# A decoder layer on eight cores: the first norm of groups 4 to 8 from rows of x loaded transposed

**Profile.** How to read it: one execution, slowest core, us unless ns; L and a number is a source line. 1 busy time by engine, 2 the same in 40 slices (tenths; PEclk the granted TensorE clock), 3 DMA queues, 4 the chain that set the end, 5 groups by cost and what they waited for, 6 DMA issues and landing times.

```text
span 2108.3 us, 39365 instructions; the slowest of 8 cores (2096.0 to 2108.3 us)
## 1 busy us (share of the span) xinstructions
PE 1978.8 (94%) x12220; PEld 1000.6 (47%) x12448; DVE 1101.7 (52%) x2184; ACT 969.8 (46%) x2117; POOL 148.3 (7%) x246
## 2 busy tenths in 40 slices
PE   5886999999999999999999999999999999999998
PEld 2443454544555445554445445444455444554443
DVE  5456356563556535455565636564455635455434
ACT  3344453445454365553533354443654446544312
POOL 1000000010000000000000000000000000000000
PEclk9999999999999999999999999999999999999999
DMA  8989689984687623336343633445233542334342
GB/s 169 216 134 196 205 142 186 216 246 132 164 188 183 224 81 131 128 125 221 121 151 142 236 113 131 135 164 193 100 112 140 205 159 88 121 104 171 117 148 113
DMA packets 90945, 329.44 MB, mean 156 GB/s; under 512 B 7968, under 2 KB 49024, under 8 KB 62464
## 3 DMA queue, kind: packets, MB, share of 16 engines
q0 software_dynamic: 71232, 240.92, 42.6%
q1 hardware_dynamic: 19520, 85.98, 11.6%
HBM read 320.05 MB, written 50.33 MB: 176 GB/s over the span
## 4 chain that ended last, share of the span: by engine, by line
PE 78%; DVE 6%; ACT 5%; issue 5%; DMA 4%; another core or an unknown queue 1%; ACTq 0%; DVEq 0%; SPq 0%; POOL 0%; POOLq 0%
PE pbank L972 20%; PE pbank L964 19%; PE pbank L791 9%; PE pbank L831 5%; PE pbank L928 5%; PE pbank L795 4%; PE pbank L938 4%; PE pbank L956 3%; PE pbank L841 3%; PE pbank L785 2%; DMA sb_wsl<-w_out 2%; ACT sb_xn L997 1%; DMA sb_wsl<-w_xqT 1%; DMA sb_wsl<-w_xkv 1%; DVE sb_hAC L1167 1%
## 5 line engine op out<-in xcount | busy, mean ns | idle before, releaser
L1043 ACT ACTIVATE sb_PT<-pbank 128x512 bf16<-128x512 f32 (+3 forms) x640 | 328.1, 532 | 437.5 <-DVE pbank L1224 324.3
L964 PE MATMUL pbank<-sb_hAC,sb_wsl 128*128 128x512 bf16 (+2 forms) x2023 | 441.7, 361 | 7.8 <-DVE sb_S_f L1268 1.6
L1316 DVE SCALAR_TENSOR_TENSOR sb_x<-pbank,sb_stat,sb_x 128x512 f32<-128x512 f32 x256 | 191.4, 749 | 162.0 <-PE pbank L972 158.9
L1328 DVE TENSOR_TENSOR sb_big<-sb_rtmp 128x512 bf16<-128x512 bf16 x256 | 108.8, 425 | 314.0 <-ACT sb_rtmp L1110 313.2
L964 PEld LDWEIGHTS pbank<-sb_hAC,sb_wsl 128*128 128x128 bf16 x2088 | 185.0, 98 | 184.1 <-issue 10.0
L972 PE MATMUL pbank<-sb_wsl,sb_big 128*128 128x512 bf16 x1119 | 259.3, 379 | 1.7
L1110 ACT ACTIVATE sb_rtmp<-pbank 128x512 bf16<-128x512 f32 x256 | 152.3, 596 | 189.5 <-PE pbank L964 184.0
L791 PE MATMUL pbank<-sb_hAC,sb_wsl 128*128 128x512 bf16 x998 | 230.5, 384 | 9.4 <-DVE sb_hAC L1167 3.3
L972 PE MATMUL pbank<-sb_kmT,sb_big 128*128 128x512 bf16 x867 | 208.0, 381 | 10.0 <-DVE sb_big L1328 8.5
L831 PE MATMUL pbank<-sb_QTx,sb_KTx 73*128 73x512 bf16 (+1 forms) x576 | 197.0, 352 | 5.2 <-ACT sb_PT L1043 2.7
L841 PEld LDWEIGHTS pbank<-sb_VA,sb_PT 128*128 128x128 bf16 x2176 | 142.0, 98 | 104.2 <-issue 14.3
(11 more groups left out here) (179 smaller groups left out, 2152.3 us busy)
## 6 DMA issues: line engine op xcount, KB each, us to landing
sb_wsl<-wcopy POOLq DMA_DIRECT2D x139, 1024.0 KB, 5.4
sb_kmT<-wcopy POOLq DMA_DIRECT2D x49, 1024.0 KB, 5.2
wcopy<-sb_wsl SPq DMA_DIRECT2D x20, 1024.0 KB, 9.7
out<-sb_x SPq DMA_DIRECT2D x32, 512.0 KB, 7.0
sb_x<-x SPq DMA_DIRECT2D x28, 512.0 KB, 9.2
sb_xt<-x SPq DMA_DIRECT2D x26, 512.0 KB, 5.8
sb_wsl<-w_up POOLq DMA_DIRECT2D x12, 1024.0 KB, 16.8
sb_wsl<-w_down POOLq DMA_DIRECT2D x8, 1024.0 KB, 16.1
```

The costliest lines, as they stand in the source:

```text
L964: i = e.matmul(bank[:, c0:c1], wk[:, k, cb * 128:(cb + 1) * 128], hAC[:, HC, k, c0:c1], start=k == 0, stop=k == 7)
L1043: e.activation(PT[:, j.n % 4, j.c:512], bank[:, j.c:512], AF.Exp).then_inc(S["ex.act"], 1)
L1316: e.scalar_tensor_tensor(xs, bank[:, :], stat[:, r2:r2 + 1], xs, ALU.mult, ALU.add).then_inc(S["dn.dve"], 1)
```

**Timings so far.**

| What | us |
|---|---|
| Time, median of 3 runs (lowest, highest) | 2113.61 (2111.88, 2115.05) |
| The profiled execution's own time | 2109.96 |
| Its span on the slowest core (all cores 2096.0 to 2108.3) | 2108.3 |
| PE busy (TensorE matmul) | 1978.8 (94%) |
| DVE busy (VectorE) | 1101.7 (52%) |
| ACT busy (ScalarE) | 969.8 (46%) |
| Chain that ended last: PE 78%, DVE 6%, ACT 5%, issue 5%, DMA 4% | |

**Computes.**

```python
def rms_norm(x, g):
    xf = x.astype(jnp.float32)
    y = xf * lax.rsqrt(jnp.mean(xf * xf, axis=-1, keepdims=True) + EPS)
    return (y * g.astype(jnp.float32)).astype(x.dtype)

h = rms_norm(x, norm_mix)                       # the first norm
proj = h @ w_in                                 # 1024 x 3088
qa, ka, va, qg, kg, vg, glr, rg = jnp.split(proj, offsets, axis=-1)
o_a = moba_attention(qa, ka, va, rp_table)      # 8 heads, own block and top 3 past blocks of 256
o_g = rms_norm(gla_chunked(qg, kg, vg, log_a), g_norm) * jax.nn.silu(rg)   # 4 heads
x = x + jnp.concatenate([o_a, o_g], axis=-1) @ w_out
x = x + cross_attention(rms_norm(x, norm_xattn), mem)
x = x + jnp.square(jax.nn.relu(rms_norm(x, norm_mlp) @ w_up)) @ w_down
out = rms_norm(x, norm_final)
```

**Patch.** For groups 3 to 7, counted from 0, the kernel gets x a second time as an input, transposed on the host (`xT`, 1024 x 2048 for each sequence, float32). GpSimd's DMA queue loads a group's 8 x 128 x 512 of it into `hAC[:, HA]`, converting to bf16, behind the slab load that takes the place of the last slab of w_in (`rest_end`). The four tiles of x are still loaded as rows into `xt`, only for their sums of squares: ScalarE squares them in place (`xq`) and takes all four reciprocal roots at once (`xr`). Four float32 matmuls (`xb`), each with one column of roots broadcast over 128 as weights and the identity as the moving side, put the roots of 512 tokens on all partitions in one bank, and ScalarE copies it to `rbc`. VectorE then scales `hAC[:, HA]` in place, one 128x512 piece at a time, by gain and root (`xh`, eight of them). The eight transposes a tile, their evictions and the scaling of the tiles go away for these groups; `linear` yields 8 times a tile instead of 10 there. Groups 0 to 2 are as before.

```diff
@@ -69,9 +69,10 @@
         self.known = {}
         self.uses = {}
         self.tile_use = {}
-        self.x_last = 0
+        self.x_first = self.x_last = 0
...
@@ -196,7 +197,7 @@
             j.at = 16 * (loads + 1)
             j.xn = last
             P.tile_use[buf] = (loads + 1, j.n + 1)
-            P.x_last = P.tile_use.get("xt", (0, 0))[1]
+            P.x_first, P.x_last = P.tile_use.get("xt", (0, 0))
...
+        turned = norms and i > 1
+
+        def scaled(n):
+            if turned:
+                for k in range(2 * n, 2 * n + 2):
+                    P.add("xh", s=(i + 1) // NG, g=(i + 1) % NG, c=k)
...
+            if turned:
+                P.add("xq", s=(i + 1) // NG, g=(i + 1) % NG, t=t)
+                if t == 3:
+                    P.add("xr", s=(i + 1) // NG, g=(i + 1) % NG)
...
+            if turned and t == 3:
+                P.add("xb", bank=P.pool(), frees=("xb.act",), s=(i + 1) // NG, g=(i + 1) % NG)
...
+            if t == 3:
+                scaled(0)
...
+            if t == 3:
+                scaled(1)
             yield False
+            if t == 3:
+                scaled(2)
...
-            if norms:
+            if t == 3:
+                scaled(3)
+            if norms and not turned:
                 norm1("x", (i + 1) // NG, (i + 1) % NG, t)
                 yield True
                 yield True
@@ -387,7 +410,7 @@
         norms = 0 < i < ngrp - 1
...
+        return Filler(attention(i), 8 * (4 * (i % NG) + 4) + 3, linear(i, norms), 2 + 4 * (10 if i == 1 else 8), totals.get(i))
...
+    xT_d = dt("xT", [nseq, D, T])
...
+        rbc = sb("rbc", [128, G], F32)
+        xst = sb("xst", [128, 12], F32)
...
-                    if j.kind == "qp":
+                    if j.kind == "qp" and gi >= 3:
+                        e.wait_ge(S["xh.dve"], 8 * (gi - 2))
+                    elif j.kind == "qp":
...
+                elif j.kind == "xb":
+                    e.wait_ge(S["xr.act"], j.n + 1)
+                    for t in range(TT):
+                        i = e.matmul(bank[:, t * 128:(t + 1) * 128], xst[:, 8 + t:9 + t].to_broadcast([128, 128]), ident_f,
+                                     start=True, stop=True)
+                    i.then_inc(S["xb.pe"], 1)
...
+                elif j.kind == "xq":
+                    e.wait_ge(S["xt"], 16 * (P.x_first + j.n + 1))
+                    e.activation(xt[:, :], xt[:, :], AF.Square, accum_out=xst[:, j.t:j.t + 1]).then_inc(S["xq.act"], 1)
+                elif j.kind == "xr":
+                    e.wait_ge(S["xq.act"], 4 * (j.n + 1))
+                    e.activation(xst[:, 4:8], xst[:, 0:4], AF.Ln, bias=EPS, scale=1.0 / D).then_inc(S["xln.x"], 1)
+                    e.wait_ge(S["xln.x"], j.n + 1)
+                    if j.n:
+                        e.wait_ge(S["xb.pe"], j.n)
+                    e.activation(xst[:, 8:12], xst[:, 4:8], AF.Exp, scale=-0.5).then_inc(S["xr.act"], 1)
+                elif j.kind == "xb":
+                    e.wait_ge(S["xb.pe"], j.n + 1)
+                    if j.n:
+                        e.wait_ge(S["xh.dve"], 8 * j.n)
+                    e.copy(rbc[:, :], bank[:, :]).then_inc(S["xb.act"], 1)
...
+                elif j.kind == "xh":
+                    if j.c == 0:
+                        e.wait_ge(S["xraw"], 16 * (gi - 2))
+                        e.wait_ge(S["xb.act"], gi - 2)
+                    e.scalar_tensor_tensor(hAC[:, HA, j.c, :], hAC[:, HA, j.c, :], gains[0][:, j.c:j.c + 1], rbc[:, :],
+                                           ALU.mult, ALU.mult).then_inc(S["xh.dve"], 1)
...
+                elif j.kind == "xq":
+                    if j.n == 0:
+                        e.wait_ge(S["xn.dve"], P.x_last)
+                    else:
+                        e.wait_ge(S["xq.act"], j.n)
+                    t0 = j.g * G + j.t * 128
+                    e.dma_start(out=xt[:, :], in_=x_d[j.s, t0:t0 + 128, :]).then_inc(S["xt"], 16)
...
+                        e.wait_ge(S["xq.act"], 4 * (NG * nseq - 3))
...
+                if 1 < P.rest_end.get(last, 0) < NG * nseq - 1:
+                    nx = P.rest_end[last] + 1
+                    e.wait_ge(S["rp.pe"], 4 * nx)
+                    c0 = nx % NG * G
+                    e.dma_start(out=hAC[:, HA], in_=xT_d[nx // NG].rearrange("(k p) t -> p k t", p=128)[:, :, c0:c0 + G]
+                                ).then_inc(S["xraw"], 16)
...
+        m["xT"] = np.ascontiguousarray(x[c * nseq:(c + 1) * nseq].transpose(0, 2, 1))
```

More of the change, by code:

```diff
@@ L71, in __init__ @@
         self.tile_use = {}
-        self.x_last = 0
+        self.x_first = self.x_last = 0
         self.mlp_norm = [0] * TT
         self.late = []
+        self.rest_end = {}
         self.wout = -1
@@ L284, in project_rest @@
             P.add("rp", bank=P.pool(), frees=("rp.act",), w=w, c=cb, **a)
+        P.rest_end[w] = i
     def attention(i):
@@ L389, in filler @@
             return Filler(iter(()), 0, iter(()), 0, totals.get(i))
-        return Filler(attention(i), 8 * (4 * (i % NG) + 4) + 3, linear(i, norms), 2 + 4 * (10 if norms else 8), totals.get(i))
+        return Filler(attention(i), 8 * (4 * (i % NG) + 4) + 3, linear(i, norms), 2 + 4 * (10 if i == 1 else 8), totals.get(i))
     def memory_products(slot):
@@ L614, in arrange @@
             for t in range(3):
-                P.add("xpre", t=t, at=P.x_last)
+                P.add("xpre", t=t)
         if ci < 0:
@@ L677, in build @@
                 "ex.act ht.act gb.act gk.act gd.act gln.act gr.act gs.act kx.act vx.act wk.act vw.act xs.act xln.act xl.act "
-                "up.act fsq.act fln.act fr.act "
+                "up.act fsq.act fln.act fr.act xq.act xln.x xr.act xb.pe xb.act "
                 "const.dve t5c.dve start.dve xn.dve norm2.dve qp.dve kp.dve ks.dve gp.dve vg.dve gm.dve top.dve "
                 "gate.dve t5.dve hr.dve ho.dve gq.dve gc.dve gr.dve gn.dve ge.dve gf.dve kx.dve vx.dve wk.dve vw.dve op.dve xp.dve xo.dve ones.dve up.dve "
-                "dn.dve fin.dve "
+                "dn.dve fin.dve xh.dve xraw "
                 "cst blk aug wgl mask t5in gfin kept0 kept1 kept2 kept3 kept4 kept5 kept6 kept7 xt px m0 m1 m2 m3 h0 h1 blk2 w0 w1 w2 w3 k0 k1 k2 k3 out0 out1 out2 out3 x1_0 x1_1 x1_2 x1_3").split():
@@ L1384, in sp_program @@
                     elif j.t == 2:
-                        e.wait_ge(S["xn.dve"], j.at)
+                        e.wait_ge(S["xq.act"], 4 * (NG * nseq - 3))
                     else:
```

**Forecast.** TensorE was taken to set the time from group 3 on. Terms -12.2 - 1.5 + 3.1 + 1.5 + 1 gave -8.1 us, taken to -9 for gaps: 2104.5 us, range 2097 to 2114.

**Outcome.** New time over old: 1.0057, so slower.

The changed kernel took 2124.68 us (median; 2113.61 us before). The ratio to the kernel before is 1.0057, 95% interval 1.0045 to 1.0068: it is slower by 0.57%, some 12 us. The forecast was 2104.5 us and faster. Ratios leave out executions in which a whole die ran at a lower clock; of one kernel of the experiments only two times remained, and it is given without an interval.

What follows compares the result with a forecast made beforehand.

Steps and rivals of the forecast that it cites:

- VectorE and ScalarE are off the path: From group 3 on, TensorE was said to set the time, so the other engines' time, scalings included, would not count.
- 5.5 us of scalings a group against 7.9 us of evictions and scalings before: VectorE, per group: eight scalings at 0.69 us replace four evictions of 1.22 us and four scalings of 0.75 us.
- 12.2 us of transposes: TensorE, groups 3 to 7: 20 tiles of eight transposes removed, at 0.61 us a tile.
- 1.5 us of waits: TensorE: the input tiles' part of 6.7 us over 11 waits for the scaled tile in all norms, saved.
- 3.1 us for four float32 matmuls a group: TensorE: matmuls added to spread the roots, 0.62 us a group, 3.1 us for five groups.
- 1.5 us for a wait and for weights: TensorE: 0.3 us added a group for weights that load unhidden and a wait on the roots.
- the 16.8 us that was taken: DMA: time to landing of a strided float32 load of a w_up slab's size, against 5.4 us for a kept slab.
- 60 to 80%: DMA engines' busy share for group 3's transposed load, which might therefore cost 1 us.
- The rival that the prediction named: The strided load stalls slabs behind it some 3 us in each of five groups: 2120 us; slower given 0.09.
- the 9 us forecast: Whole kernel: saving forecast from terms summing to -8.1 us, taken to -9 for gaps around a tile's transposes.

**Why the prediction was wrong.**

**The main cause.** In the five stages where the change works TensorE had some 3 us less to do, and lost more by waits: its idle time grew by 13.3 us and what the lower clock costs by 1.7 us. The waits come from two things that lie off TensorE, both of them places in the order of the work. First, the eight scalings of a group, 746 ns each, lie in three successive steps in VectorE's queue, in front of work that TensorE needs at once: with them left out the ratio to the kernel before fell from 1.0057 to 1.0007. Second, the changed kernel has 34 steps of linear attention in a stage instead of 42, which moves all of it against cross-attention and the MLP: without the scalings, the kernel took 1.0007 at the new spacing and 0.9932 at the old one. With the old spacing and the scalings put behind the linear attention's last tile, all work of the change kept, the kernel took 0.9959 (0.9939 to 0.9979) of before, where the change as made took 1.0057. The two do not simply add: with the old spacing and the scalings still bunched in front of that tile's reduction and norm it was level with before (2110.87 and 2114.49 us beside 2110.93 us), 12.4 us more in the five stages than with the scalings last.

**The step that failed: "VectorE and ScalarE are off the path".** The prediction compared sums, 5.5 us of scalings a group against 7.9 us of evictions and scalings before, and found VectorE relieved. The sum is right (1101.7 to 1091.3 us busy over the span) and says nothing of the moment. Before, this work came tile by tile over the whole stage, 2 us at a time; now 6 us come in three steps, within some 11 us (1152.7 to 1163.9 us in one stage of core 1), from the last slice of the up-projection into the down-projection. The chain of the changed kernel (core 1), in order of time (start, us, what), shows the way that it takes:

```profile
1152.74 1.41 DVE sb_hAC L1216 x2
1154.15 0.61 DVE sb_gstat L1311
...
1154.84 0.21 ACT sb_gstat L1102
...
1155.82 0.60 ACT sb_rtmp L1159
...
1156.51 0.44 DVE sb_big L1383
...
1157.08 2.12 PE pbank L1006 x9
```

Two scalings, the reduction behind them, ScalarE's root that waits for it, the relu behind that root, the square, and only then the down-projection, which needs the last slice, while TensorE has nothing else to do. The Trainium skill, TensorE: Matmul & The Clock Gate, section Architectural detail: the array is 16× 32×32, not 1× 128×128, says that the queues of ScalarE and VectorE are strictly first in, first out; this trace agrees, as the relu stood 2.4 us behind a root that it does not depend on. Such waits took 10.0 us in five stages on this core. This chain is one way and not the whole cost: with the first two scalings put behind the reduction the wait for the square fell by 3.9 us, and the ratio stayed at 1.0057.

**What was not priced: the spacing.** The fall from 10 steps a tile to 8 was told in the change, and the prediction gave it no term. The kernel before shows a sign of it already, since group 7 has 34 steps there and group 3 has 42, with the same attention. TensorE was idle for 7.6 us in the stage of group 7 and for 6.0 us in that of group 3, though no norm of a next group is slotted into the former. The waits of PE that differ most, in the stage of group 3 (688 to 951 us), then in that of group 7 (1672 to 1932 us):

```profile
PE pbank L841 <- ACT sb_PT L1043: 1.8, 2, 1.6
```

```profile
PE pbank L841 <- ACT sb_PT L1043: 4.0, 4, 2.0
PE pbank L972 <- DVE sb_big L1328: 1.5, 3, 0.7
```

In the changed kernel group 3's stage has the same wait as group 7's, 2.04 us. VectorE and TensorE there:

```profile
754.71 0.42 DVE L1299 TENSOR_TENSOR sb_qtl<-sb_QKG,sb_eb 64x256 bf16<-64x256 bf16 x1
755.05 0.42 DVE L1300 TENSOR_TENSOR sb_ktl<-sb_QKG,sb_enb 64x256 bf16<-64x256 bf16 x1
755.48 0.61 DVE L1302 SCALAR_TENSOR_TENSOR sb_khT<-sb_QKG,sb_eb,sb_enb 128x128 bf16<-128x128 bf16 x2
756.01 0.95 DVE L1279 TENSOR_TENSOR pbank<-pbank,sb_t5b 128x256 f32<-128x256 f32 x3
```

```profile
757.17 0.25 PE L869 MATMUL pbank<-sb_VA,sb_PT 128*128 128x65 bf16 x3 [2.04 <-ACT sb_PT L1077]
```

Six small operations of the linear attention (`gq`), of which the last four are shown, stand in front of the attention's bias additions (L1279), and the exponentials and TensorE wait behind them. This is one example. When the spacing alone was given back to the kernel without scalings, the five stages went from 1238.9 to 1224.9 us and TensorE's idle time from 36.5 to 29.1 us. On core 1 the waits for the exponentials fell from 7.2 us in six to 5.2 us in four, and those for the square of the relu from 6.8 to 0.9 us, which is more. Why the relu's square comes late at the new spacing even without scalings was not followed up.

**What was saved: near in sum, made up otherwise.** The prediction took 13.7 us off (12.2 us of transposes, 1.5 us of waits). The kernel before with the first norm of these groups left out took 0.9923 of before (0.9894 to 0.9952), 16 us less, and 13.2 us less in the five stages: 9.4 us of TensorE's busy time, 3.8 us of idle time. So the 12.2 us of transposes, 0.61 us a tile, were too much. The 0.61 us are the busy time of a burst, and the trace has the next matmul start before that time is over. From the start of the burst to the start of the next matmul, in the kernel before (core 1), it is 0.45 us:

```profile
1102.53 0.61 PE L785 MATMUL pbank<-sb_ident_b,sb_xn 128*128 128x128 bf16 x8
1102.98 0.33 PE L831 MATMUL pbank<-sb_QTx,sb_KTx 73*128 73x384 bf16 x1
```

The Trainium skill, TensorE: Matmul & The Clock Gate, section Wait — 56ns, not 53.3ns?, has 55.6 ns from start to start for matmuls of 128 columns at the full clock, by which eight would take 0.44 us, an estimate; the trace agrees.

And the transposes' wait for the scaled tile, of which the prediction gave 1.5 us to these tiles, was none of theirs: on core 1 it was 5.8 us in 10 waits before and 6.0 us in 10 after, with these transposes gone. By which of the norm's operations the 3.8 us of idle time came was not tried apart; likely by those on ScalarE and VectorE, in front of others as above.

**What was added on TensorE: the sum right, by luck.** Predicted were 3.1 us for four float32 matmuls a group in each of five groups and 1.5 us for a wait and for weights, 4.6 us in all. In the changed kernel these matmuls take 0.89 us a group from start to start, 4.5 us for five, and nothing waits in front of them:

```profile
1142.96 1.06 PE L922 MATMUL pbank<-sb_cst,sb_xst 128*128 128x128 f32 x8
1143.85 3.62 PE L998 MATMUL pbank<-sb_hAC,sb_wsl 128*128 128x512 bf16 x16
```

The row that gave the 3.1 us has four records for two matmuls (3.7 us of busy time for 24 records), and the four new matmuls are eight records. So the prediction counted half of the records, priced them by busy time, which is too much, and added a wait that did not come; the errors cancel.

**The DMA: right that it fits, and cheaper than thought.** The transposed load took 10 us to landing instead of the 16.8 us that was taken, and no engine is seen to wait for it. The first one was issued at 500 us, where the DMA engines of the kernel before are 40 to 50% busy and not 60 to 80%. The rival that the prediction named, a load that holds back the slabs behind it (2120 us), came near the measured time by coincidence: with the load kept and the scalings last the kernel took 0.9959 of before.

**The gain that was there.** With the scalings behind the last tile and the old spacing the change gives 8.7 us, near the 9 us forecast, but not by the forecast's terms. Of the 8.0 us that the five stages then save, TensorE's work gives some 3 us, where the transposes less the new matmuls were forecast at 7.6 us (from start to start they are 4.5 us; the rest stays open); idle time gives 2.3 us and the clock 2.5 us, for which the forecast had 1.5 us of waits. The nearness is in part luck. For the change as made the forecast is wrong by the 10.6 us that hung on the scalings and by the spacing, which without the scalings cost 14.0 us in the five stages.

**What to carry to other kernels.**

A sum of busy time relieves an engine on paper only: when work that was spread over a stage is gathered at its end, look at what stands behind it in that engine's queue, then at what stands behind that in the next engine's, above all where TensorE turns from one product to the next and needs the last slice at once. Where a change adds or drops steps of a schedule that is spread by counting steps, the spacing of everything in it is part of the change: keep the count, and test the change apart from it. Price a burst of short matmuls from its start to the start of the next matmul, not by its busy time.

**What the runs showed of the hardware.**

Short waits of TensorE can cost more than their length. The granted clock around the longest wait of the changed kernel (core 1; stretch, us, busy and count of each engine, then PEclk, DMA share, GB/s):

```profile
1390.00:1395.40 5.40, 5.40 (x33) 2.46 (x31) 3.33 (x6) 1.57 (x5) 0.53 (x1) 1.00 0.04 12
1395.40:1398.30 2.90, 0.05 (x1) 0.08 (x1) 1.73 (x5) 1.31 (x4) 0.00 (x0) 1.00 0.88 331
1398.30:1401.70 3.40, 3.40 (x13) 1.46 (x14) 2.95 (x6) 0.38 (x1) 0.00 (x0) 0.51 0.07 27
```

TensorE idled 2.85 us, and in the next 3.4 us the granted clock was 0.51, the lower of the two levels (1.2 GHz of 2.4), which costs another 1.7 us. On cores 1 and 3, each of the seven falls of the kernel before and the seven of the changed one in these five stages came within 1.1 us of the end of a wait of 1.6 to 2.9 us. Not every such wait brought one: core 1 of the changed kernel had 13 waits of 1.4 us or more there, and three falls. In the five stages 6.8 us were lost to the clock in the changed kernel, 5.1 us before, and 2.6 us in the faster arrangement with the scalings last.
